# Eight-core trunk layer: queries' transposes and TensorE's gate rows moved two steps later in the attention prep, mLSTM's weighted keys made on GpSimd

### What is the reference?

```
h = RMSNorm(x) * (1 + scale1) + shift1
mq, mk, mv, mo, gates, q_lat, kv_lat, k_rope = split(h @ w_in)
# group A: bidirectional mLSTM, 4 heads x 128, chunkwise; per chunk and direction:
#   out = (q k^T * weights) v + decayed q C ;  C = decay * C + (w * k)^T v
# group B: attention, 8 heads: q = RMSNorm(RMSNorm(q_lat) @ w_q_up), rotary on the last 32 of 96
#   k, v = ckv @ w_kv_up, k normalised over its head; softmax(q k^T) v
x = x + g1 * (concat(groupA, groupB) @ w_out)
x = x + g2 * (relu(RMSNorm(x) * (1 + scale2) + shift2) @ w_up)^2 @ w_down
```

### Which lines change?

Three edits. In `prep_order` the item `qT` i moves from step 2i+1 to step 2i+3, for TensorE and for ScalarE's copy alike. TensorE's part of `rows` k becomes an item of its own at step 3k+4, two steps after the parts of the other engines; P's list grows from 16 to 18 steps by this. And `kw` leaves VectorE's `ahead`: GpSimd makes it in a new `weighted`, unit 0 ahead of the first `Cd`, unit u+1 ahead of the `Cd` that waits for C of unit u; TensorE's update waits for GpSimd's event instead of VectorE's.

```diff
--- before.py
+++ after.py
@@ -466,17 +466,19 @@
 
         feature = [(p, b) for b in range(len(key_blocks(J))) for p in range(4)]
         n_steps = max(len(feature), J.NK)
-        for n in range(max(n_steps, 16)):
+        for n in range(max(n_steps, 18)):
             if n < J.NK:
                 yield "kv", n
             if n < len(feature):
                 yield "kf", feature[n]
             if n % 2 == 0 and n // 2 < 8:
                 yield "q", n // 2
-            if n % 2 == 1 and n // 2 < 8:
-                yield "qT", n // 2
+            if n % 2 == 1 and 0 <= (n - 3) // 2 < 8:
+                yield "qT", (n - 3) // 2
             if n in (2, 5, 8, 11, 14):
                 yield "rows", (n - 2) // 3
+            if n in (4, 7, 10, 13, 16):
+                yield "rows on TensorE", (n - 4) // 3
             if n % 2 == 0 and 0 <= (n - 6) // 2 < len(kr_blocks(J)):
                 yield "kr", (n - 6) // 2
 
@@ -658,9 +660,9 @@
                 for t in range(t0, t1):
                     mm = pe.transpose(pt[0:32, (t - t0) * 128:(t - t0 + 1) * 128], J.krb[:, t, :], identb[:])
                 mm.then_inc(*at_pe(j, "krT", i))
-            elif what == "rows":
+            elif what == "rows on TensorE":
                 tensor_rows(q, J, i)
-            else:
+            elif what == "qT":
                 pt, freed = trs.take((j, "qT", i), at_act, j, "qT", i)
                 q.wait_ge(*freed)
                 q.wait_ge(*at_dve.of(j, "nope", i))
@@ -819,7 +821,7 @@
                     mm = pe.matmul(out, lhsT=J.Pm[k][:, sl], rhs=J.v1[:, x.tile, h, 0:129], start=not x.state, stop=True)
                 mm.then_inc(*ml_pe(j, "O", u))
             q.wait_ge(*ml_dve.of(j, "C", u - 1))
-            q.wait_ge(*ml_dve.of(j, "kw", u))
+            q.wait_ge(*ml_pool.of(j, "kw", u))
             for h in range(4):
                 mm = pe.matmul(pU[:, h // 2, (h % 2) * 129:(h % 2) * 129 + 129], lhsT=J.kw[u % 2][:, h * 128:(h + 1) * 128], rhs=J.v1[:, x.tile, h, 0:129], start=True, stop=True)
             mm.then_inc(*ml_pe(j, "U", u))
@@ -1422,8 +1424,6 @@
 
         def ahead(x):
             u, cols = x.u, slice(x.tile * 128, (x.tile + 1) * 128)
-            q.wait_ge(*ml_pe.of(j, "U", u - 2))
-            dve.tensor_tensor(out=four(J.kw[u % 2][:]), in0=four(J.ktok[:, x.tile, :]), in1=J.TS[:, 1, x.row:x.row + 4].unsqueeze(2).to_broadcast([128, 4, 128]), op=ALU.mult).then_inc(*ml_dve(j, "kw", u))
             if not x.full:
                 return
             k = x.f % 2
@@ -1672,13 +1672,21 @@
             pool.tensor_tensor(out=J.Cd[ci][:], in0=J.Cst[ci][:], in1=J.TS[:, 2, row:row + 4].unsqueeze(2).to_broadcast([128, 4, 129]), op=ALU.mult).then_inc(*ml_pool(j, "Cd", u))
 
         q.wait_ge(*ml_dve.of(j, "TS"))
+        def weighted(x):
+
+            q.wait_ge(*ml_pe.of(j, "U", x.u - 2))
+            pool.tensor_tensor(out=J.kw[x.u % 2][:].rearrange("p (h c) -> p h c", h=4), in0=J.ktok[:, x.tile, :].rearrange("p (h c) -> p h c", h=4), in1=J.TS[:, 1, x.row:x.row + 4].unsqueeze(2).to_broadcast([128, 4, 128]), op=ALU.mult).then_inc(*ml_pool(j, "kw", x.u))
+
         behind = {x.prev: x for x in J.units if x.prev >= 0}
+        weighted(J.units[0])
         if J.isS:
             for x in J.units:
                 if x.prev < 0:
                     q.wait_ge(*l_st[x.ci].of(j, "st"))
                     decayed(x.ci, x.row, x.u)
         for x in J.units:
+            if x.u + 1 < len(J.units):
+                weighted(J.units[x.u + 1])
             if x.next is not None:
                 q.wait_ge(*ml_dve.of(j, "C", x.u))
                 decayed(x.ci, x.next, behind[x.u].u)
```

### What does the profiler show before the change?

One profiled execution on the slowest core, in us unless ns is written; L12 is line 12 of the kernel. 1 busy time (PEld: TensorE's weight loads), 2 busy tenths in 40 slices (PEclk: granted clock), 3 DMA queues, 4 the chain that ended last, 5 costly groups with the idle time before them and its releaser, 6 DMA issues.

```text
span 1482.1 us, 18591 instructions; the slowest of 8 cores (1472.0 to 1482.1 us)
## 1 busy us (share of the span) xinstructions
PE 1142.8 (77%) x6232; PEld 571.1 (39%) x6232; DVE 613.3 (41%) x994; ACT 589.9 (40%) x1106; POOL 386.2 (26%) x315
## 2 busy tenths in 40 slices
PE   0478786559999566689999977885456658999998
PEld 0234443223444254334444433442334423444443
DVE  1113333552545567543333332225355845333333
ACT  2054544469999533231121124355483223111211
POOL 2010103130000325532432531111202444244233
PEclk9998997789999787799999998997567869999999
DMA  9971012023442300493616673000003359452702
GB/s 163 165 138 29 29 30 71 0 43 57 61 75 37 57 1 1 101 187 54 100 33 125 94 200 92 13 17 1 13 0 58 36 99 192 73 75 40 114 15 99
DMA packets 67567, 103.28 MB, mean 70 GB/s; under 512 B 12116, under 2 KB 38228, under 8 KB 67476
## 3 DMA queue, kind: packets, MB, share of 16 engines
q0 software_dynamic: 41696, 64.02, 28.5%
q1 hardware_dynamic: 25780, 38.10, 9.2%
HBM read 152.94 MB, written 11.68 MB: 111 GB/s over the span
## 4 chain that ended last, share of the span: by engine, by line
PE 59%; DVE 12%; ACT 11%; issue 9%; DMA 5%; POOL 2%; another core or an unknown queue 1%; DVEq 0%; POOLq 0%; ACTq 0%; SPq 0%
PE pbig_p L888 15%; PE psm_p L876 14%; PE pbig_p L563 5%; PE pbig_p L855 4%; PE pbig_h L708 4%; PE pbig_h L734 3%; DMA wi_S<-w_in 3%; PE pbig_p L582 3%; ACT Eb_S L1057 2%; PE psm_p L549 2%; PE pbig_p L636 1%; PE pbig_p L572 1%; DVE Cst_S L1461 1%; ACT junk L926 1%; DVE rcpb_P L1322 1%
## 5 line engine op out<-in xcount | busy, mean ns | idle before, releaser
L1057 ACT ACTIVATE Eb_S<-pbig_h,ssk_S 128x1024 bf16<-128x1024 f32 x144 | 150.5, 1130 | 9.0 <-PE pbig_h L708 8.7
L888 PE MATMUL pbig_p<-wd_S,ub_S 128*128 128x512 bf16 x512 | 114.2, 383 | 3.3 <-DVE ub_S L1510 3.3
L876 PE MATMUL psm_p<-h2T_S,wu_S 128*128 128x512 bf16 x512 | 113.5, 383 | 3.0 <-ACT rl_S L1152 3.0
L876 PE MATMUL psm_p<-h2T_P,wu_P 128*128 128x512 bf16 x512 | 113.4, 382 | 3.0 <-ACT rl_P L1152 3.0
L1711 POOL TENSOR_TENSOR xmid_S<-xmid_S,tmpy_S 128x1024 f32<-128x1024 f32 x32 | 75.1, 2347 | 153.2 <-DVE tmpy_S L1519 153.2
L1711 POOL TENSOR_TENSOR xmid_P<-xmid_P,tmpy_P 128x1024 f32<-128x1024 f32 x32 | 75.0, 2345 | 151.4 <-DVE tmpy_P L1519 151.4
L888 PE MATMUL pbig_p<-wd_P,ub_P 128*128 128x512 bf16 x512 | 112.3, 379 | 0.0
L1152 ACT ACTIVATE rl_P<-psm_p 128x512 bf16<-128x512 f32 x64 | 38.1, 597 | 173.0 <-PE psm_p L876 158.0
L1152 ACT ACTIVATE rl_S<-psm_p 128x512 bf16<-128x512 f32 x64 | 38.0, 597 | 167.7 <-PE psm_p L876 167.0
L734 PE MATMUL pbig_h<-Eb_S,V_S 128*128 128x512 bf16 x288 | 88.3, 383 | 4.6 <-DVE ocp_S L1319 4.3
L708 PE MATMUL pbig_h<-QT_S,KT_S 96*128 96x512 bf16 x288 | 87.8, 387 | 3.2 <-ACT ssk_S L1035 2.5
(11 more groups left out here) (425 smaller groups left out, 2079.4 us busy)
## 6 DMA issues: line engine op xcount, KB each, us to landing
xt_S<-xs SPq DMA_DIRECT2D x16, 512.0 KB, 4.8
wabb_S<-w_ada POOLq DMA_DIRECT2D x8, 1024.0 KB, 8.9
wu_S<-w_up POOLq DMA_DIRECT2D x4, 2048.0 KB, 24.2
wd_S<-w_dn POOLq DMA_DIRECT2D x4, 2048.0 KB, 34.6
wu_P<-w_up POOLq DMA_DIRECT2D x4, 2048.0 KB, 23.9
wd_P<-w_dn POOLq DMA_DIRECT2D x4, 2048.0 KB, 34.2
waba_S<-w_ada POOLq DMA_DIRECT2D x4, 1024.0 KB, 26.1
xmid_S<-xs SPq DMA_DIRECT2D x8, 512.0 KB, 13.4
```

Of the source, the lines that this page charges most:

```text
L876: mm = pe.matmul(ps[:, :], lhsT=J.wu[qq % 2][:, c, fb * 128:(fb + 1) * 128], rhs=J.h2T[:, c, g * 512:(g + 1) * 512], start=c == 0, stop=c ...
L888: mm = pe.matmul(pb[:, nb * 512:(nb + 1) * 512], lhsT=J.ub[g][:, fb, tt * 128:(tt + 1) * 128], rhs=J.wd[qq % 2][:, fb, nb * 512:(nb + 1) * ...
L1057: act.activation(out=J.Eb[n % 3][:], in_=where[(j, "st", n)][:, :], func=AF.Exp, scale=J.ssk[:, i, h:h + 1]).then_inc(*at_act(j, "E", n))
```

### How long did it take before?

| | us |
|---|---|
| median of 3 runs (lowest, highest) | 1485.55 (1482.5, 1600.99) |
| the profiled execution, its own time | 1484.05 |
| span of its slowest core | 1482.1 |
| spans of the 8 cores | 1472.0 to 1482.1 |
| busy in the span: PE, DVE, ACT, POOL | 1142.8, 613.3, 589.9, 386.2 |
| shares of the chain that ended last: PE, DVE, ACT, issue, DMA | 59%, 12%, 11%, 9%, 5% |

### Faster or slower?

Run time went down by 2.9%.

The changed kernel took **1441.09 us** (median of four runs, 1436.88 to 1441.72), the kernel before, on the same chip, 1484.88. The ratio, time after over time before, is 0.9705 with a 95% interval of 0.9687 to 0.9722: 43.8 us faster. The forecast was 1440. Some executions of any of these kernels have a lower granted clock on some cores and take some per cent longer; the ratios leave them out, and the profile of e4 is the only one here of that kind. The stages show how the sum came to the forecast.

A forecast was written before the change was run, and what follows sets the result against it. It took the preps as a chain passed between engines and the mLSTM as leaning on VectorE without filling it. Gains 15.8 + 16.5 + 12.6 = 44.9 from 1484.05 give 1439.2, plus 1.5 for the median: 1440 us, range 1428 to 1461.

The forecast's parts named there:

- P's prep: P's attention prep, first squares of queries to first matmul of heads: 66.3 to 49.7 us, a gain of 16.5.
- within 1 us in P's step 8: P's prep: TensorE passes its gate-rows part within 1 us of VectorE's moved-up rows; costed at nothing.
- S's prep: S's attention prep: later transposes restart TensorE sooner; 91.9 to 76.1 us, a gain of 15.8.
- The rounds: S's prep walked between squares of queries 0 to 7, then to the heads, at the low clock; sum 76.1 us.
- rival (c): Prep: clock goes to 2.4 GHz as waits go, rounds fall to ScalarE's 7.4 us; 1430 us, chance 0.08.
- VectorE's 4.1 us of gate scans: S's prep, round 3: VectorE runs the k=1 gate scans before it can sum, making the round 9.2 us.
- Their gain is inside those rounds: Preps: moving TensorE's gate rows removes its 3.74 and 6.9 us waits, already counted in the rounds.
- The tile: S's prep, rounds 4 and 5: rotary keys hold the single `ptr` tile, delaying queries' transposes; 9.6 and 9.5 us.
- 3 us to spare: End of S's prep: rotary keys' copy takes 9.4 us in all, inside the last 13.2, with some 3 spare.
- mLSTM: Both mLSTM stages: weighted keys on GpSimd at 1.0 us each gain 12.6 us (10 to 13).
- (b): mLSTM gains nothing because GpSimd's round in `last` units becomes as long as VectorE's was; 1453 us, chance 0.08.
- (d): Whole change: neither part shows, as the fence is reached at another engine's pace; 1485 us, chance 0.03.

The follow-up runs named there:

- e4: The kernel before with only TensorE's part of the gate rows two steps later, keys on VectorE; ratio 0.9877 (0.9574 to 1.018).
- e12: The kernel before with P's states n collected and written in the out stage, and weighted keys on GpSimd; ratio 0.9858.
- e6: The changed kernel with two extra 512-column matmuls before each kv product in both preps; ratio 0.970 of the kernel before.
- e3: The kernel before with only the queries' transposes two steps later, weighted keys on VectorE; ratio 0.9858 (0.9604 to 1.0112).
- e7: The changed kernel with the rotary keys' transposes right behind the kv products of their step; ratio 0.9704 of the kernel before.
- e8: The changed kernel with each weighted-keys instruction made twice on GpSimd; ratio 0.9734 of the kernel before.
- e10: The changed kernel with GpSimd's sum of the two directions in P waiting for VectorE's state C; ratio 0.9665 of the kernel before.
- e1: The changed kernel with weighted keys back on VectorE, both prep moves kept; 1447.98 and 1463.48 us, no ratio.
- e11: The kernel before with only P's states n collected in one tile and written in the out stage; ratio 0.9907.
- e2: The kernel before with only the weighted keys moved to GpSimd; ratio 1.0042 (0.9994 to 1.0091).
- e9: A repeat of the kernel before with only the weighted keys moved to GpSimd; ratio 0.9964 (0.9923 to 1.0005).

### Why the prediction came out right, and which steps missed

**P's prep, right.** 16.5 forecast, 16.2 measured. But its step "within 1 us in P's step 8" missed: L756 still waits 3.6 us for VectorE's scans.

**S's prep, mechanism right, size off by 4.9 us.** The rounds were to be 7.1, 9.3, 9.2, 9.6, 9.5, 10.2, 8.0 and 13.2; they are 6.1, 9.3, 7.0, 10.5, 8.8, 10.1, 7.8 and 11.8 (squares at 235.91, 241.96, 251.30, 258.27, 268.77, 277.57, 287.65 and 295.47, heads at 307.29). The step that failed is the length of the single rounds. I had walked with the low clock's pieces from the earlier trace rows and kept rival (c), the clock, at 0.08 as an all-or-nothing case. It came in part: 0.86 granted for 0.76 on core 3, 0.86 to 0.89 on all. The kernel before seems to show what that is worth: core 6 had 0.83 there and took 88.7 us, the others 91.8 to 92.4 at 0.76. 3.2 us for 0.07 would be 4.6 to 5.5 for 0.10 to 0.12, the size of the miss. But other rows speak against so simple a price. In e12 the prep is that of before, and four cores had 0.67 there and still took 91.1 to 92.2 us. In the changed kernel's round 7, foreseen as 8.0 us at the low clock, the clock was at 0.56 and the round took 7.82; round 3 had 1.00. These are S's prep on core 6 of e12, then rounds 3 and 7 on core 3 of the changed kernel:

```profile
240.80:331.90 91.10, 52.82 (x239) 25.53 (x243) 51.68 (x122) 52.37 (x99) 27.32 (x36) 0.67 0.17 41
...
251.30:258.27 6.97, 4.38 (x34) 2.44 (x32) 5.83 (x13) 5.42 (x10) 1.34 (x2) 1.00 0.00 0
...
287.65:295.47 7.82, 5.48 (x24) 2.65 (x23) 5.18 (x10) 5.54 (x10) 1.37 (x3) 0.56 0.00 1
```

And e6, made to raise the clock, did not raise it. How much of the 4.9 us is the clock stays open. The single rounds were wrong in both directions: the first, the third and the way from squares 7 to the heads 1.1, 2.2 and 1.4 us too long, the fourth 0.9 too short. For the third a cause can be read. I had put VectorE's 4.1 us of gate scans before a sum inside it. They ran later, across the squares of queries 3 at 258.27, and held up the sum of the fourth round:

```profile
256.68 1.30 DVE L1362 TENSOR_TENSOR_SCAN A_S<-onesr_S,psm_r 32x128 f32<-32x128 f32 x3
...
258.48 1.30 DVE L1368 TENSOR_TENSOR_SCAN Mr_S<-gr_S 32x128 f32<-32x128 f32 x3
...
261.19 0.94 DVE L1281 TENSOR_REDUCE ssq_S<-sqq_S 128x8 f32<-128x768 f32 x1
```

The two rounds together took 17.5 us for the 18.8 foreseen. Smaller slips of the working: the earlier trace rows give 1.9 us between 311.9 and 313.81, not 2.1, P's 66.3 - 49.7 is 16.6, and P's six `last` units add up to 7.2; none of them moves the sum by more than 0.2 us.

**The gate rows.** "Their gain is inside those rounds" was true and hid the larger half: the rows alone give 11.1 of S's 20.7. Without them (e3) S's prep would be 82.3.

**The tile.** The rotary keys held the transposes up as foreseen (7.2 us of waits), but by e7 that costs 1.0 us, as ScalarE and VectorE set the pace. The heads did not wait for the copy of the keys: issued at 297.48, it takes 9.0 us to land in this kernel for the 8.0 of the earlier trace rows, and the heads start at 307.29. Of the 3 us to spare that had been foreseen 0.8 are left.

**mLSTM, sizes right, place wrong.** `kw` was put at 1.0 us and takes 1.04; the stages lost 5.0 and 6.8 against 5.5 and 7.1, and the light units' loop is 2.06 for 2.1. The step that failed is one left unsaid: that a shorter mLSTM of P is a shorter time. Its end is the landing of n's last write, and of 6.8 us 3.3 came back before the first output matmul in the median core. No rival named it. (b) had the keys gain nothing, but through GpSimd's own load, which e8 refutes; (d) had a fence that another engine sets, but weighed it by the engines' busy shares, for all parts at once, and at 0.03. The row was there: SP's waits and the chain of before have `o_n` in them, and the earlier trace rows gave P's mLSTM a DMA share of 0.38 against 0.11 in S, which I read past.

**The other stages** are 4.1 us longer in sum (out stage of S 1.6, start of P's prep 1.4), for nothing that I foresaw. The 1.4 us before P's prep is in all kernels that have both the moves and the keys on GpSimd (15.3 to 16.1 us, e10 15.7) and not in e1, e11 or e12 (14.4); e2 and e9 lie between (15.1, 14.7). What it is stays open.

So the 44.9 came out as 41.5 in the medians of the stages: 4.9 more in S's prep, 3.3 less behind P's mLSTM, 4.1 less in other stages, 0.9 less in the remaining terms. The slowest core's time fell by 43.8. That the sum met the time to 1 us was luck: misses of both signs, three of them of 3 to 5 us, nearly cancelled.

### What carries over to other kernels?

Before a stage's gain is put into a sum, read what the fence at its end waits for, the DMA queues too: a transfer that was just hidden can be the next bound, and eight of 2 KB in 4-byte elements were enough here to fill all DMA engines of some cores. In an order written by hand, an engine's part of an item belongs where its inputs are already old; each in-order engine that alternates with another deserves its own place in the list. And when waits go, walk the stage with the matmuls' durations at both levels of the clock; here the walk at one level was 4.9 us too long, and how much of that was the clock is open.

### What did the runs show of the hardware?

A write of 2 KB in 4-byte elements from SBUF landed 10.74 us after its issue at a DMA share of 0.5, 14.5 to 15.9 at a share near 1. The issue itself then takes longer and blocks the queue: on core 3 rows of L1810 in the changed kernel last 0.50 to 5.13 us, and one of C's (L1809) in e10 4.29; on core 1 of the changed kernel, at a share of 0.40 to 0.68, none of L1810 lasts over 1.29.

A VectorE instruction with both inputs in SBUF that starts 0.4 us behind a GpSimd instruction takes 1.44 us instead of 0.68; where it starts first, it keeps its 0.68 and GpSimd's `Cd` beside it takes 1.36 instead of 1.05. `kw` itself, the same operation on both engines, is 1.04 us on GpSimd and 0.68 on VectorE where nothing beside it holds it. The Trainium skill (GPSIMD Engine Reference, section 3) has GpSimd about twice as slow; here the factor is 1.5.
